# A transformer block's down projection by seven products in stages of its own, with sums begun in PSUM and part of x in DRAM

## The edit

The down projection becomes 24 units of its own (3 groups of 12 chunks, 8 units of 256 output features each), every one of seven products of six matmuls over 512 tokens. A group's eight units stand between the gate and the up product of the pair after the group. In all units (gate, up, down) the seven products now accumulate onto each other in PSUM: four sums N, Y, Z, V are kept, ScalarE copies a partial sum from one PSUM bank to another to begin the next (and to SBUF once), and VectorE takes the results out with three operations. The signs of some operands are turned so that the additions fit. VectorE makes five more sums of the activations of each pair (the combinations that the down products need). Of the four additions to x in a down unit, GpSimd does two. Since the activations of six pairs and their combinations are kept, four of the 16 rows of x lie in DRAM by turns: SyncE writes rows out and fetches others back during the first two units of each group. Weights of all units go through the same three buffers. The order of x's features is turned by 512 for the last stage, which is undone outside.

```diff
...
+GP = 6
+NG = 3
+LP = NP - GP * NG
+LG = 2 * LP
...
+UNITS = [("u", 1, 0)]
+for _p in range(2, NP):
+    UNITS.append(("g", _p, 0))
+    if _p % GP == 0:
+        UNITS += [("d", _p // GP - 1, _j) for _j in range(8)]
+    UNITS.append(("u", _p, 0))
+NU = len(UNITS)
...
+    def sums(self, k):
+        return [self.gacc(b) if KIND[k] == "g" else self.bank(b) for b in BANKS[k]]
...
+    e.wait_ge(s.h2c, 16)
+    e.wait_ge(s.sq2, 16)
+    for dc in range(12, 16):
+        e.dma_start(out=dt["xsp"][dc], in_=m.xres[:, dc, :]).then_inc(s.d_spill, 16)
+    e.wait_ge(s.d_spill, 64)
+    for k in range(NU):
+        kind, g, j = UNITS[k]
+        if kind == "d" and j < 2:
+            gone, place = down_place(g, j)
+            come = (gone + 6) % 8
+            e.wait_ge(s.y_out, DONE[k])
+            e.wait_ge(s.x21, DOWNS[k])
+            e.wait_ge(s.x22, DOWNS[k])
+            for f in range(2):
+                e.dma_start(out=dt["xsp"][2 * gone + f], in_=m.xres[:, 2 * place + f, :]).then_inc(s.d_spill, 16)
+            e.wait_ge(s.d_spill, 64 + 32 * (2 * g + j + 1))
+            for f in range(2):
+                e.dma_start(out=m.xres[:, 2 * place + f, :], in_=dt["xsp"][2 * come + f]).then_inc(s.d_fetch, 16)
+    e.wait_ge(s.y7, KIND.rindex("d") + 1)
+    for f in range(4):
+        e.dma_start(out=m.xres[:, 12 + f, :], in_=dt["xsp"][8 + f]).then_inc(s.d_fetch, 16)
...
+    def load_unit(k):
+        kind, p, j = UNITS[k]
+        sl = k % 3
+        for f in range(2):
+            if kind == "d":
+                dst, src = m.rawd[sl][:, 2 * f:2 * f + 2, :], dt["w_dn"][16 * p + 2 * j + f]
+            else:
+                dst, src = m.rawq[sl][:, 2 * f:2 * f + 2, :], (dt["w_gate"] if kind == "g" else dt["w_up"])[2 * p + f]
+            e.dma_start(out=dst.rearrange("p a b -> p (a b)"), in_=src).then_inc(s.d_raw[2 * sl + f], 16)
...
+    def down_21(k):
+        kind, g, j = UNITS[k]
+        if j == 6:
+            e.wait_ge(s.d_fetch, 64 * (g + 1))
+        e.wait_ge(s.z_out, k + 1)
+        e.tensor_tensor(out=x_half(m, k, 0, 1), in0=x_half(m, k, 0, 1), in1=m.c21[:, 0:512], op=ALU.add).then_inc(s.x21, 1)
+    def down_22(k):
+        e.wait_ge(s.v_out, k + 1)
+        e.tensor_tensor(out=x_half(m, k, 1, 1), in0=x_half(m, k, 1, 1), in1=m.t[:, 0:512], op=ALU.add).then_inc(s.x22, 1)
...
+        load_unit(k)
+        if k == KIND.rindex("d") + 3:
+            load_wdl(2)
+    e.wait_ge(s.y7, NU - 2)
+    load_wdl(0)
+    e.wait_ge(s.y7, NU - 1)
     load_wdl(1)
...
                 e.wait_ge(s.h2c, kc + 1)
+            if c == 3 and kc == 12:
...
+        if c >= 2:
+            for k in range(3):
+                n = min(GC, NQ - GC * k)
+                ins = e.matmul(ps[:, (b0 + k) * 512 + n:(b0 + k + 1) * 512], lhsT=m.raw[2][:, c % 2, 15, :],
+                               rhs=m.h2T[:, 15, 0:512 - n], start=False, stop=True, skip_group_check=True)
...
+    def product(k, role, w, x, first=False):
+        kind, p, j = UNITS[k]
+        to = m.sums(k)[role]
+        for i in range(GP if kind == "d" else 8):
+            lhs = w[:, 128 * i:128 * i + 128]
+            start = first and i == 0
+            last = i == (GP if kind == "d" else 8) - 1
+            if kind == "g":
+                e.matmul(to[:, 0:256], lhsT=lhs, rhs=m.h7[:, x, i, 0:256], start=start, stop=last, skip_group_check=True)
+                ins = e.matmul(to[:, 256:513], lhsT=lhs, rhs=m.h7[:, x, i, 256:513], start=start, stop=last, skip_group_check=True)
+            else:
+                rhs = m.h7[:, x, i, 0:512] if kind == "u" else m.operand(i, x)
+                ins = e.matmul(to, lhsT=lhs, rhs=rhs, start=start, stop=last, skip_group_check=True)
+        return ins
+    def sum_n0(k):
...
+        if k == 0:
+            e.wait_ge(s.hn, 21)
+            e.wait_ge(s.hs, 1)
+        if KIND[k] == "d" and UNITS[k][2] == 0:
+            e.wait_ge(s.cmb, 5 * GP * (UNITS[k][1] + 1))
+        if KIND[k] == "g":
+            e.wait_ge(s.n_zero, GIDX[k])
+        elif k >= 1 and KIND[k - 1] == "g":
+            e.wait_ge(s.z_out, k)
+        elif k >= 2 and KIND[k - 2] == "g":
+            e.wait_ge(s.v_out, k - 1)
+        elif k >= 2:
+            e.wait_ge(s.n_out, k - 1)
+        product(k, 0, raw[:, 3], B11M12, KIND[k] != "g").then_inc(s.n0, 1)
+    def sum_y4(k):
+        e.wait_ge(s.ws, 4 * k + 1)
+        e.wait_ge(s.y_seed, k + 1)
+        product(k, 1, m.moved_weights(k)[1][:, T4], B22).then_inc(s.y4, 1)
+    def sum_n3(k):
+        e.wait_ge(s.m5, k + 1)
+        product(k, 0, m.moved_weights(k)[1][:, T3], B11).then_inc(s.n3, 1)
+    def sum_y1(k):
+        e.wait_ge(s.ws, 4 * k + 2)
+        e.wait_ge(s.z_seed, k + 1)
+        if k == 0:
+            e.wait_ge(s.hs, 2)
+        product(k, 1, m.moved_weights(k)[1][:, T1], B22M11).then_inc(s.y1, 1)
+    def sum_z2(k):
...
+        product(k, 2, m.moved_weights(k)[0][:, 0], B21).then_inc(s.z2, 1)
...
+    def sum_v6(k):
+        e.wait_ge(s.ws, 4 * k + 3)
+        e.wait_ge(s.v_seed, k + 1)
...
+        product(k, 3, m.moved_weights(k)[0][:, 2], B11M21).then_inc(s.v6, 1)
+    def sum_y7(k):
+        e.wait_ge(s.ws, 4 * k + 4)
...
-    def down(p):
...
-                ins = e.matmul(m.bank(down_bank(i, n)), lhsT=m.wdn[w % 4][:, kc, :],
-                               rhs=m.actb[(DG * g + kc) % 10][:, 512 * half:512 * half + 512], start=(kc == 0), stop=(kc == DG - 1))
-            ins.then_inc(s.dn_mm, 1)
+        product(k, 1, m.moved_weights(k)[0][:, 1], B12).then_inc(s.y7, 1)
...
                     for kc in range(LG):
                         if u == 0 and kc == LG - 2:
-                            e.wait_ge(s.ux, 10 * (NP - 2) + 5)
+                            e.wait_ge(s.y_out, DONE[NU - 1])
...
     gate(2)
     gate(3)
...
+    for k in range(NU):
+        sum_y4(k)
+        sum_n3(k)
+        sum_y1(k)
+        sum_z2(k)
+        sum_v6(k)
+        if k + 1 < NU:
+            sum_n0(k + 1)
+        sum_y7(k)
     last_down()
...
+    def seed_y(k):
+        n, y, z, v = m.sums(k)
+        w = 513 if KIND[k] == "g" else 512
...
+        if k == 0:
+            e.wait_ge(s.g_mm, 4)
+        else:
+            e.wait_ge(s.z_out, k)
+        e.activation(out=m.m5[:, 0:w], in_=n, func=AF.Copy).then_inc(s.m5, 1)
+    def seed_z(k):
+        n, y, z, v = m.sums(k)
+        e.wait_ge(s.y4, k + 1)
...
+            e.wait_ge(s.z_out, k - 1)
+        e.activation(out=z, in_=y, func=AF.Copy).then_inc(s.z_seed, 1)
+    def seed_v(k):
+        n, y, z, v = m.sums(k)
+        e.wait_ge(s.y1, k + 1)
...
+        e.activation(out=v, in_=y, func=AF.Copy).then_inc(s.v_seed, 1)
...
+    def take_z(k):
+        w = 513 if KIND[k] == "g" else 512
...
+        e.wait_ge(s.m5, k + 1)
+        if KIND[k] != "g" and k >= 1 and DOWNS[k - 1] > 0:
+            e.wait_ge(s.x21, DOWNS[k - 1])
+        e.tensor_tensor(out=to, in0=m.sums(k)[2], in1=m.m5[:, 0:w], op=ALU.subtract).then_inc(s.z_out, 1)
...
+    def take_n(k):
...
+        e.wait_ge(s.z_out, k + 1)
+        if k >= 1 and DOWNS[k - 1] > 0:
+            e.wait_ge(s.x22, DOWNS[k - 1])
+        e.tensor_tensor(out=m.t[:, 0:w], in0=c21, in1=m.sums(k)[0], op=ALU.add).then_inc(s.n_out, 1)
...
+    def take_v(k):
...
+        e.wait_ge(s.v6, k + 1)
+        e.wait_ge(s.n_out, k + 1)
+        e.tensor_tensor(out=to, in0=m.sums(k)[3], in1=m.t[:, 0:w], op=ALU.subtract).then_inc(s.v_out, 1)
...
+    def up_12(k):
...
+        e.wait_ge(s.n3, k + 1)
+        e.wait_ge(s.sl[1], p)
+        e.scalar_tensor_tensor(out=m.act[p % GP][:, B12, :], in0=m.sums(k)[0], scalar=-1.0, in1=m.g[1][:, 0:512],
+                               op0=ALU.mult, op1=ALU.mult).then_inc(s.a12, 1)
+    def up_21(k):
...
+        e.wait_ge(s.z_out, k + 1)
+        e.wait_ge(s.sl[0], p)
+        e.scalar_tensor_tensor(out=up_half(p, 0, 1), in0=m.c21[:, 0:512], scalar=sign(p), in1=m.g[0][:, 512:1024],
+                               op0=ALU.mult, op1=ALU.mult).then_inc(s.a21, 1)
...
+    def up_11(k):
+        p = UNITS[k][1]
+        e.wait_ge(s.y7, k + 1)
+        e.scalar_tensor_tensor(out=up_half(p, 0, 0), in0=m.sums(k)[1], scalar=sign(p), in1=m.g[0][:, 0:512],
+                               op0=ALU.mult, op1=ALU.mult).then_inc(s.y_out, 1)
...
+    def combine(p):
+        i = p % GP
+        a, c = m.act[i], m.comb[i]
...
+        e.tensor_tensor(out=c[B11M12 - 4], in0=a[:, B11, :], in1=a[:, B12, :], op=ALU.subtract).then_inc(s.cmb, 1)
+        e.tensor_tensor(out=c[B22M11 - 4], in0=a[:, B22, :], in1=a[:, B11, :], op=ALU.subtract).then_inc(s.cmb, 1)
+        e.tensor_tensor(out=c[B11M21 - 4], in0=a[:, B11, :], in1=a[:, B21, :], op=ALU.subtract).then_inc(s.cmb, 1)
+        e.wait_ge(s.cmb, 5 * p + 1)
+        e.tensor_tensor(out=a[:, B12, :], in0=a[:, B12, :], in1=a[:, B22, :], op=ALU.subtract).then_inc(s.cmb, 1)
+        e.wait_ge(s.cmb, 5 * p + 3)
+        e.tensor_tensor(out=a[:, B21, :], in0=a[:, B22, :], in1=a[:, B21, :], op=ALU.subtract).then_inc(s.cmb, 1)
+    def down_12(k):
...
```

(190 more changed lines are left out.)

522 lines of the change are left out of this document (199 added, 323 removed).

## What the kernel has to compute

```python
# x (2, 4096, 2048), d_ff 5632, one layer
h = rms_norm(x, attn_norm_w)
q, k, v, gate_b, gate_c, u = split(h @ w_in)
attn = banded_attention(q, k, v, sinks)
conv = gate_b * dwconv3(gate_c * u)
x = x + concat(rms_norm(attn), rms_norm(conv)) @ w_out
h = rms_norm(x, ffn_norm_w)
g = dwconv3(h @ w_gate, ffn_conv_w, ffn_conv_b)
x = x + (silu(g) * (h @ w_up)) @ w_down
return rms_norm(x, final_norm_w)
```

## Where the time went without the edit

| | |
|---|---|
| median of 3 runs | 1339.27 us (1339.24 to 1494.37) |
| the profiled execution, its own time | 1336.55 us |
| its span | 1335.5 us |
| TensorE busy | 1285.5 us (96%) |
| VectorE busy | 921.8 us (69%) |
| ScalarE busy | 418.2 us (31%) |
| GpSimd busy | 249.5 us (19%) |
| share of TensorE in the chain that ended last | 89% |

### Profiler output for the unedited kernel

How to read it: one execution, slowest core, us unless ns; L and a number is a source line. 1 busy time by engine, 2 the same in 40 slices (tenths; PEclk the granted TensorE clock), 3 DMA queues, 4 the chain that set the end, 5 groups by cost and what they waited for, 6 DMA issues and landing times.

```text
span 1335.5 us, 24334 instructions; the slowest of 8 cores (1331.8 to 1335.5 us)
## 1 busy us (share of the span) xinstructions
PE 1285.5 (96%) x8498; PEld 809.7 (61%) x8498; DVE 921.8 (69%) x1474; ACT 418.2 (31%) x808; POOL 249.5 (19%) x346
## 2 busy tenths in 40 slices
PE   5999999999999988999999999999999999999996
PEld 3667767666666545555666665556666655566565
DVE  4666678745533498787777777877776778777656
ACT  4645666632233312122222202222221121222333
POOL 1125545510010010111101111111011111100163
PEclk9999999999999988999999999999999999999997
DMA  9794333335973062665456556545565565543715
GB/s 224 202 162 77 65 61 61 61 60 110 254 127 63 1 109 41 99 86 75 66 91 94 80 81 93 90 65 81 82 93 79 83 93 80 84 76 63 119 54 200
DMA packets 46758, 126.38 MB, mean 95 GB/s; under 512 B 5288, under 2 KB 17840, under 8 KB 46128
## 3 DMA queue, kind: packets, MB, share of 16 engines
q0 software_dynamic: 35600, 97.38, 47.1%
q1 hardware_dynamic: 11040, 27.45, 6.2%
HBM read 213.78 MB, written 8.39 MB: 166 GB/s over the span
## 4 chain that ended last, share of the span: by engine, by line
PE 89%; DVE 5%; DMA 3%; issue 2%; ACT 1%; SPq 0%; POOL 0%; DVEq 0%; ACTq 0%; POOLq 0%
PE ps L887 19%; PE ps L826 18%; PE ps L640 17%; PE ps L788 9%; PE ps L789 9%; PE ps L696 8%; PE ps L928 3%; DMA arena<-xB 1%; DMA arena<-xA 1%; DVE arena L1428 1%; DVE arena L1546 1%; PE ps L668 1%; PE ps L683 1%; PE ps L616 1%; PE ps L659 1%
## 5 line engine op out<-in xcount | busy, mean ns | idle before, releaser
L826 PE MATMUL ps<-arena 128*128 128x512 bf16 x1176 | 262.1, 384 | 8.7 <-DVE arena L1406 4.6
L788 PE MATMUL ps<-arena 128*128 128x256 bf16 x1120 | 248.2, 274 | 3.8 <-DVE arena L1453 3.8
L887 PE MATMUL ps<-arena 128*128 128x512 bf16 x1152 | 251.6, 379 | 0.0
L789 PE MATMUL ps<-arena 128*128 128x257 bf16 x1120 | 248.1, 274 | 0.0
L640 PE MATMUL ps<-arena 128*128 128x342 bf16 (+1 forms) x1536 | 236.1, 309 | 0.1
L826 PEld LDWEIGHTS ps<-arena 128*128 128x128 bf16 x1176 | 116.0, 99 | 147.2 <-issue 15.8
L887 PEld LDWEIGHTS ps<-arena 128*128 128x128 bf16 x1152 | 112.7, 98 | 135.9
L640 PEld LDWEIGHTS ps<-arena 128*128 128x128 bf16 x1536 | 146.3, 97 | 68.6 <-issue 0.4
L1541 DVE TENSOR_TENSOR arena<-ps,arena 128x512 f32<-128x512 f32 x192 | 129.2, 689 | 59.3 <-PE ps L887 59.2
L1125 ACT ACTIVATE arena<-ps 128x513 f32<-128x513 f32 x20 | 12.1, 603 | 354.0 <-PE ps L789 348.7
L788 PEld LDWEIGHTS ps<-arena 128*128 128x128 bf16 x1120 | 110.0, 98 | 19.5 <-issue 4.3
(11 more groups left out here) (155 smaller groups left out, 1558.2 us busy)
## 6 DMA issues: line engine op xcount, KB each, us to landing
arena<-w_gate POOLq DMA_DIRECT2D x44, 512.0 KB, 9.6
arena<-w_up POOLq DMA_DIRECT2D x44, 512.0 KB, 7.8
arena<-w_dn POOLq DMA_DIRECT2D x96, 192.0 KB, 7.7
arena<-w_in POOLq DMA_DIRECT2D x32, 512.0 KB, 6.2
arena<-xT SPq DMA_DIRECT2D x16, 513.0 KB, 17.9
arena<-w_out POOLq DMA_DIRECT2D x16, 512.0 KB, 6.2
arena<-xB SPq DMA_DIRECT2D x16, 321.0 KB, 15.5
arena<-xA SPq DMA_DIRECT2D x16, 320.0 KB, 16.0
```

What stands on the lines that cost most here:

```text
L788: e.matmul(ps[:, c0:c0 + 256], lhsT=w[:, kc, :], rhs=m.h7[:, h, kc, 0:256], start=(first and kc == 0), stop=(kc == 7), skip_group_check=no ...
L789: ins = e.matmul(ps[:, c0 + 256:c0 + 513], lhsT=w[:, kc, :], rhs=m.h7[:, h, kc, 256:513], start=(first and kc == 0), stop=(kc == 7), skip_ ...
L826: ins = e.matmul(m.bank(bank), lhsT=w[:, kc, :], rhs=m.h7[:, h, kc, 0:512], start=(first and kc == 0), stop=(kc == 7), skip_group_check=no ...
L887: ins = e.matmul(m.bank(down_bank(i, n)), lhsT=m.wdn[w % 4][:, kc, :], rhs=m.actb[(DG * g + kc) % 10][:, 512 * half:512 * half + 512], sta ...
```

## Measured

New time over old: 1.0348, so slower.

The change made the kernel slower. Its median is 1402.76 us of 8 runs (1382.03 to 1561.72), against 1338.53 us before, and the ratio of the least disturbed executions is 1.0348 (95% interval 1.0325 to 1.0371). The forecast was 1313 us. In some executions pairs of cores run stretches of some 150 us at a granted clock of 0.81 and the time is longer: even the three shortest executions here (1382.03 to 1388.87 us) had a pair at a mean clock of 0.952 to 0.955, while three of a later timing had none and took 1374.71 to 1378.59 us, against 1338.45 before.

What follows compares the result with a forecast made beforehand. TensorE was taken to bound the kernel, busy every microsecond from 600 to 1200 us. From 1339.3 us, less 31.5 for removed matmuls, plus 5 at the entry, came 1313 us; range 1306 to 1330 us.

Steps and rivals of the forecast that it cites:

- The 31.5 us for 144 matmuls, all on TensorE's path: Down products: 1152 matmuls of 512 columns become 1008; the 144 removed, 218 ns each, save 31.5 us in full.
- The moves of x find the DMA engines about half busy: Row moves of x during down groups: claimed to fit on DMA engines about half busy, with no time added.
- Weight loads keep their rate: Loads of weights for all units: claimed to continue at the same rate as before, with no time added.
- VectorE, ScalarE and GpSimd hide their work: Units beside TensorE's matmuls: added work must hide; VectorE near 75% busy, ScalarE four 0.6 us copies, GpSimd two 1.27 us additions.
- three weight sums of half the width, estimated at 0.6 us each: VectorE in an up unit: half-width sums at 0.6 us, within 12.3 us of work against 12.2 us of matmuls.
- seeds on ScalarE behind a silu that waits for taps: Rival, ScalarE: 1.5 us a unit over 65 units, 97 us more, 1405 us; chance of slower by over 2%: 0.07.
- 5 us more at the entry: Entry, around 480 to 520 us: second input product waits for fourth input sum, early units for VectorE; about 5 us lost.

## Afterwards

### Why the prediction was wrong

**The main cause.** The change lays rows of x in DRAM at steps of 4104 bytes, so that only every 64th of them starts at a multiple of 512 bytes. A write-out in that layout takes 20.2 us for two rows of x (1.05 MB) and holds up the loads of down weights that share the DMA engines. A load then lands 17 to 20 us after its issue in place of 8.5, and TensorE stands still twice in each of the three groups of down products. With the rows at steps of 4608 bytes and everything else untouched, the write-out takes 10.2 us, TensorE does not wait for down weights, and the kernel takes 1303.67 us (one execution), where the kernel before took 1338.91 beside it. The changed kernel itself took 1378.59 us (before 1338.45 beside it) when it was timed once more. With rows of 4096 bytes at steps of 4096, timed four times, it takes 1304.85 us, ratio 0.9763 (0.9748 to 0.9779); this is called the repaired kernel below. With the write-outs of the groups left out and the fetches kept, it takes 1310.23 us.

**Where the 71 us went.** The slowest core of the changed kernel, in an execution in which no core had one of the long stretches at a clock of 0.81, spans 1373.6 us, and the slowest with aligned starts 1302.6. The busy time of their engines:

```profile
PE 1273.5 (93%) x8360; PEld 799.7 (58%) x8360; DVE 897.0 (65%) x1447; ACT 527.4 (38%) x1026; POOL 280.3 (20%) x346
PE 1254.0 (96%) x8360; PEld 795.8 (61%) x8360; DVE 893.9 (69%) x1447; ACT 528.4 (41%) x1026; POOL 280.4 (22%) x346
```

Of the 71.0 us between them, 48.7 are six waits for down weights, and 19.5 are TensorE busy for longer with the same 8360 matmuls. That fits the lower clock: TensorE's granted clock falls to 0.50 while it stands still and stays there as it resumes (0.83 on average from 640 to 700 us, against 1.00 with aligned starts). With fast moves and two weight loads a group held back instead, the picture is the same: 46.4 us of waits cost 59 us of time, and TensorE is busy 16.0 us longer (1267.0 against 1251.0 us) than without the holding back. The Trainium skill, TensorE: Matmul & The Clock Gate, What's actually happening, says that the clock is gated by default and that activity releases it; the 0.50 right after a stall agrees.

The cost differs between executions: in the first profile, six cores without long stretches at 0.81 span 1347 to 1359 us with 35 to 43 us of waits, in the later one all eight span 1363 to 1374 us with 44 to 51 us. The rest of the first median, 1402.76 us, comes from the long stretches: in that profile cores 0 and 1 had them, and span 1398.3 and 1405.0 us.

**The 31.5 us for 144 matmuls, all on TensorE's path: right.** Down and up have 2184 matmuls of 512 columns in place of 2328. TensorE is busy 1254.0 us with aligned starts, 31.5 less than the 1285.5 before, and the repaired kernel is 31.7 us faster than before (1336.59 to 1304.85). In sum every matmul removed was worth its 218 ns.

**"The moves of x find the DMA engines about half busy": this step failed.** I judged the moves by the mean share of the DMA engines (0.55), and gave them no term in the sum, where stalls and lower clock cost the 71 us above. The share says how long the engines are taken, not how much they can still carry, and the average hid what a transfer does while it lasts. In the changed kernel the engines count as busy all through a write-out (a share of 1.02 from 637 to 657 us) while they move 122 GB/s, and 49 to 89 in parts of it, where the repaired kernel moves 169 at a share of 0.84. There was no row before for a store to DRAM of this shape, and I took none as needed. I did not look at the row length of 4104 bytes at all. Moving x was not the fault in itself: without any moves in the groups the kernel took 1310.09 us, no less than with aligned ones.

**"Weight loads keep their rate": failed with it.** Beside the write-outs a packet of a weight load takes 543 ns, beside the aligned ones 296 ns, though the loads are the same. In the first stall VectorE was ready for the weights 7.2 us after their issue and TensorE ran out of work after 12.9 us, so the buffers cannot cover a load that takes 17 to 20 us, and can cover one of 8.5.

**VectorE, ScalarE and GpSimd hide their work: right.** In the repaired kernel VectorE is busy 447 of 600 us in the middle (74.5%, before 75.1%), ScalarE 221 (before 126), and TensorE 594. One price was off without harm: three weight sums of half the width, estimated at 0.6 us each for gate and up, take 0.68, which makes an up unit's work 12.5 us and not 12.3. With the two additions of a down unit moved from GpSimd to VectorE the changed kernel's waits stayed at 36.5 us, and an execution without long stretches at 0.81 took 1350.87 us. The rival that I named, seeds on ScalarE behind a silu that waits for taps, did not happen, and that its time, 1405 us, lies close to the measured 1402.76 is chance: TensorE's waits for ScalarE's work in PSUM are 9.1 us in all in the repaired kernel, three of them, two before 560 us (3.2 and 2.6) and one after 900 us (3.3).

**5 us more at the entry, where the down products have not begun: not borne out.** From 420 to 600 us TensorE waits 9.1 to 12.2 us over the cores of the repaired kernel, where it waited 14.2 to 15.7 before. The first write-out, of four rows of x, falls into that time. SyncE waits 19.6 to 30.4 us for it with odd starts and 3.7 to 5.9 with aligned ones. That may be why the kernel without any move in the groups, whose first write-out still had odd starts, took 5.2 us more than the repaired one: its slowest core waited 16.4 us from 420 to 600 us. But the changed kernel, with the same first write-out, waited only 9.8 to 12.9 there in one profile, so this is not shown.

**What stays open.** How an odd start makes a write slow was not shown. The runs changed the step between rows, and the starts with it; a row with an odd start at an aligned step was not run, nor which multiple below 512 is enough. The Trainium skill, DMA: Bandwidth & Descriptors, How a descriptor splits into AXI transactions, says that a transfer is cut at multiples of 256 bytes, and that where its start lies off such a boundary the first piece begins at the boundary below it. By that rule, and if each row is one transfer, a row of 4104 bytes is 17 pieces from any of these starts, and one of 4096 bytes is 16 or 17, an estimated 6% more at most. The packets here took 284 ns with odd starts against 177 with aligned ones, 60% more for rows of the same 4104 bytes, so more than that rule is at work. Fetches with odd starts were not slow (6.5 to 9.9 us, against 9.2 to 9.8 with aligned ones beside the same loads), which points at writing. Long stretches at a granted clock of 0.81 on one pair of cores, or two, mark many executions with stalls, with slow writes and without (all 14 of the changed kernel's first timing had a pair at a mean of 0.96 or less), and 6 of 31 of the kernel before, which has no such stalls. In the profiled one the two of them begin at the stalls of the first and of the second group. What starts them was not found.

### What to carry to other kernels

When a buffer is moved out to DRAM, look at the stride of its rows there as well as at its bytes: here 4104 in place of 4608 or 4096 was the difference between some 3% slower and over 2% faster. A mean DMA share of half is no licence for a new transfer; ask how long a load may take before its reader stalls, and what a slow transfer on the same engines makes of that time. And when TensorE is busy throughout, a stall costs more than its length (59 us for 46.4 us of waits here), since the clock comes back later.

### What the runs showed of the hardware that I had not expected

- A write of 4104-byte rows from SBUF to DRAM: 20.2 us for 1.05 MB when rows follow at 4104 bytes, 10.2 us when they follow at 4608, with weight loads running beside both. Reading them back shows no such difference (7.4 against 9.2 us a row of x).
- A slow transfer on one DMA queue slows another queue's packets: those of the weight loads take 543 ns beside write-outs with odd starts and 296 beside aligned ones.
- VectorE's last weight sum of a down unit takes nearly twice as long while GpSimd adds beside it. The sums of 768 columns by form, core 4 of the changed kernel:

```profile
L1588 DVE TENSOR_TENSOR arena<-arena 128x768 bf16<-128x768 bf16 x24 | 23.8, 993 | 0.0
L1578 DVE TENSOR_TENSOR arena<-arena 128x768 bf16<-128x768 bf16 x24 | 13.2, 550 | 0.0
L1583 DVE TENSOR_TENSOR arena<-arena 128x768 bf16<-128x768 bf16 x24 | 13.2, 550 | 0.0
```

L1588 stands where GpSimd's first addition runs (641.02 beside 640.39 in the timeline). With the additions on VectorE the same sum takes 551 ns. The Trainium skill, SBUF — State Buffer, SBUF: two separate sides, says that VectorE and GpSimd share a pair of ports that one of them holds for a whole instruction; 993 against 551 ns agrees.
